# A hybrid decoder layer: 24 gate blocks of the input projection are computed inside the delta rule and the attention

## The edit

The front keeps six places of each step (the two conformer blocks, z, q, k, v) and leaves out the six gates. It keeps h in four token groups, and saves the last group to DRAM. The delta rule and the attention change places, ahead of the conformer norm; the delta rule computes the gates of token groups 0 and 1, the attention those of groups 2 and 3, by a class that issues a few products between their own matmuls. Gates are stored without the sigmoid, and the merges apply it. Both mixers are fully unrolled and write their outputs to DRAM, from where the merges load them. The delta rule's solve is no longer split into halves, its output accumulates in one PSUM bank, and two of its eight banks go to the gates; the attention keeps two score banks in place of four. The masks are built inside the delta rule.

```diff
 def front(...):
+    PLACES = (0, S_CONV, S_Z, S_Q, S_K, S_V)
+    NBLK = SHORT_BLOCKS + KC * len(PLACES)
-    NBLK = SHORT_BLOCKS + KC * STEP
...
+            sp.wait_ge(e["h_lo_done"], NS)
+            sp.dma_start(h_saved[0], c.h_hi[NG - 1][:, :, :].bitcast(F32)).then_inc(h_out, 16)
+            sp.dma_start(h_saved[1], c.h_lo[NG - 1][:, :, :].bitcast(F32)).then_inc(h_out, 16)
...
+class GateStream:
+    BLOCKS = [(j, s) for j in range(KC) for s in range(S_GATE, S_Z)]
+    N = len(BLOCKS)
+    GROUPS = 2 * N
+    PER = 3 * KD
...
+    def high(self, act, f):
...
+        act.wait_ge(self.w_in[f % 2], f // 2 * 16 + 16)
+        if f >= 2:
+            act.wait_ge(self.projected, 2 * f - 2)
+        act.activation(self.w_hi[:, f % 2, :, :], self.raw[:, f % 2, :, :], ACT.Copy).then_inc(self.hi_done, 1)
...
+    def products(self, pe, n):
+        for at in range(self.at, min(self.at + n, self.GROUPS * self.PER)):
+            q, r = divmod(at, self.PER)
+            f, g, p = q // 2, self.groups[q % 2], q // 2 % 2
+            if r == 0:
+                if q % 2 == 0:
+                    pe.wait_ge(self.lo_done, f + 1)
+                if q >= 2:
+                    pe.wait_ge(self.copied, q - 1)
+            k, kind = divmod(r, 3)
+            w = self.w_lo if kind == 2 else self.w_hi
+            h = self.c.h_lo if kind == 1 else self.c.h_hi
+            last = pe.matmul(self.pp[:, q % 2, :], w[:, p, k, :], h[g][:, k, :], start=(r == 0), stop=(r == self.PER - 1))
...
+    def copy(self, act, q):
+        act.wait_ge(self.projected, q + 1)
...
+        act.activation(self.res[:, q % 2, :], self.pp[:, q % 2, :], ACT.Copy).then_inc(self.copied, 1)
+        if q % 2:
+            self.high(act, (q + 3) // 2)
...
+def delta_rule(nc, c, kept, wide, w_blocks, rows_dram, dn_norm, o_dram):
...
+            for r in range(NT + 1):
+                n, t = r, r - 1
+                if t >= 0:
+                    read_state(t)
...
+                gram(n)
+                stream.products(pe, 8)
+                if t >= 0:
+                    new_values(t)
+                turn_a(n)
+                stream.products(pe, 8)
+                turn_v(n)
+                if t >= 0:
+                    use_values(t)
+                stream.products(pe, 8)
+                for l in range(1, LEVELS):
+                    middle(n, l)
+                    stream.products(pe, 6)
+                    outer(n, l)
+                    stream.products(pe, 2)
+                    if l == 4 and t >= 0:
+                        turn_o(t, n)
...
 def forgetting_attention(...):
+        big = ph.ps("big", [P, 2, G])
-        big = ph.ps("big", [P, NG, G])
...
                 for i in range(NT):
+                    if h == 0 and i == 2:
+                        pe.wait_ge(h_in, 32)
+                    stream.products(pe, 4)
                     if i + 1 < NT:
                         score(i + 1)
+                    stream.products(pe, 3)
                     turn_group(i, 0)
                     for s in range(segs[i]):
                         if s + 1 < segs[i]:
                             turn_group(i, s + 1)
+                        stream.products(pe, 4)
                         weigh_group(i, s)
...
 def gated_merge(...):
+            if o_dram is not None:
+                for g in range(NG):
+                    sp.dma_start(oT[:, :, g * G:(g + 1) * G], o_dram.rearrange("h p t -> p h t")[:, :, g * G:(g + 1) * G]).then_inc(o_in, 16)
...
+            def open_gate(p, i):
+                act.wait_ge(gate_in[p], i * 16 + 16)
+                act.activation(gate[:, p, :, :], gate[:, p, :, :], ACT.Sigmoid).then_inc(opened, 1)
...
 def build(nc, a):
+                    delta_rule(nc, c, kept, wide, a["w_blocks"], rows_dram, a["dn_norm"], o_dram[0])
+                forgetting_attention(nc, c, wide, a["w_blocks"], rows_dram, h_saved, o_dram[1])
...
                 conformer_norm(nc, c, oT, wide, a["ln_g"], a["ln_b"])
                 gated_merge(nc, c, oT, wide, a["w_mix"], 2, merged, True)
-                forgetting_attention(nc, c, oT, wide, rows_dram)
-                gated_merge(nc, c, oT, wide, a["w_mix"], 1, merged, False)
-                delta_rule(nc, c, oT, kept, wide, rows_dram, a["dn_norm"])
-                gated_merge(nc, c, oT, wide, a["w_mix"], 0, merged, False)
+                gated_merge(nc, c, oT, wide, a["w_mix"], 1, merged, False, o_dram[1])
+                gated_merge(nc, c, oT, wide, a["w_mix"], 0, merged, False, o_dram[0])
```

More of the change, by code:

```diff
@@ L138, in _ @@
             st.wait()
[L141 to L173, removed]
 def split_products(eng, out, w_hi, w_lo, x_hi, x_lo, n):
@@ L224, in place, with source @@
         def place(n):
-            return divmod(n - SHORT_BLOCKS, STEP)
+            j, at = divmod(n - SHORT_BLOCKS, len(PLACES))
+            return j, PLACES[at]
+        def source(m):
+            if m <= SHORT_BLOCKS:
+                return m
+            j, s = place(m - 1)
+            return 1 + SHORT_BLOCKS + j * STEP + s
         def is_conv(n):
@@ L236, in bank, with half @@
             return pn[:, g, :] if n == 0 else pp[:, g, :]
+        def half(h, s):
+            return h[s // 2][:, :, s % 2 * NW:(s % 2 + 1) * NW]
         def group(n, g):
@@ L390, in high_h @@
                 act.wait_ge(e["h_done"], s + 1)
[L391 removed]
+                act.activation(half(c.h_hi, s), xt[s % XB], ACT.Copy).then_inc(e["h_hi_done"], 1)
             def high_part(m):
@@ L730, in _ @@
             for g in range(NG):
+                if o_dram is not None:
+                    act.wait_ge(o_in, (g + 1) * 16)
                 act.activation(o_hi[:, :, g * G:(g + 1) * G], oT[:, :, g * G:(g + 1) * G], ACT.Copy).then_inc(o_hi_done, 1)
+            def open_gate(p, i):
+                act.wait_ge(gate_in[p], i * 16 + 16)
+                act.activation(gate[:, p, :, :], gate[:, p, :, :], ACT.Sigmoid).then_inc(opened, 1)
+            for p in range(2):
+                open_gate(p, 0)
             with act.Fori(1, KD // 2) as i:
@@ L734, in _ @@
                     high_part(i * 2 + p, p, i)
+                for p in range(2):
+                    open_gate(p, i)
         @block.vector
@@ L781, in _, with make_corner, make_upper @@
             add(KD - 1, 1)
-def forgetting_attention(nc, c, oT, wide, rows_dram):
+def make_corner(pool, st, out, sign):
+    st.did(pool.memset(out[:, :], 0.0))
+    st.wait()
+    st.did(pool.affine_select(out=out[:, :], in_=out[:, :], compare_op=ALU.is_ge, fill=-BIG,
+                              base=0, pattern=[[sign, P]], channel_multiplier=-sign))
+    st.wait()
+def make_upper(pool, st, out):
+    st.did(pool.memset(out[:, :], 1.0))
+    st.wait()
+    st.did(pool.affine_select(out=out[:, :], in_=out[:, :], compare_op=ALU.is_gt, fill=0.0,
+                              base=0, pattern=[[1, P]], channel_multiplier=-1))
@@ new lines, in make_level @@
+def make_level(pool, st, c, l):
+    n = 1 << l
+    for m, row_lo, row_hi, col in ((c.below, n, 2 * n, (n - 1, -1)), (c.above, 0, n, (-n, 1))):
+        st.did(pool.memset(m[:, l, :], 1.0))
+        v = m[:, l, :].rearrange("p (b s) -> p b s", s=2 * n)
+        nb = P // (2 * n)
+        for base, pat, mult in ((-row_lo, [[-2 * n, nb], [0, 2 * n]], 1),
+                                (row_hi - 1, [[2 * n, nb], [0, 2 * n]], -1),
+                                (col[0], [[0, nb], [col[1], 2 * n]], 0)):
+            st.wait()
+            st.did(pool.affine_select(out=v, in_=v, compare_op=ALU.is_ge, fill=0.0, base=base,
+                                      pattern=pat, channel_multiplier=mult))
+    st.wait()
@@ new lines, with __init__, load, low @@
+class GateStream:
[3 more added lines that the diff above has]
+    PER = 3 * KD
+    def __init__(self, ph, c, w_blocks, wide, groups):
+        self.c, self.w_blocks, self.wide, self.groups, self.at = c, w_blocks, wide, groups, 0
+        self.raw = ph.sb("s_raw", [P, 2, KD, P])
+        self.w_hi, self.w_lo = ph.sb("s_w_hi", [P, 2, KD, P], F32R), ph.sb("s_w_lo", [P, 2, KD, P], F32R)
+        self.res = ph.sb("s_res", [P, 2, G])
+        self.pp = ph.ps("s_pp", [P, 2, G])
+        self.w_in, self.stored = ph.sems("s_w_in", 2), ph.sems("s_stored", 2)
+        self.hi_done, self.lo_done, self.projected, self.copied = (ph.sem(f"s_{n}") for n in ("hi_done", "lo_done", "projected", "copied"))
+    def load(self, sp, f):
+        if f >= self.N:
+            return
+        j, s = self.BLOCKS[f]
+        if f >= 2:
+            sp.wait_ge(self.lo_done, f - 1)
+        sp.dma_start(self.raw[:, f % 2, :, :], self.w_blocks[1 + SHORT_BLOCKS + j * STEP + s]).then_inc(self.w_in[f % 2], 16)
+    def high(self, act, f):
+        if f >= self.N:
+            return
+        act.wait_ge(self.w_in[f % 2], f // 2 * 16 + 16)
+        if f >= 2:
+            act.wait_ge(self.projected, 2 * f - 2)
+        act.activation(self.w_hi[:, f % 2, :, :], self.raw[:, f % 2, :, :], ACT.Copy).then_inc(self.hi_done, 1)
```

(182 more changed lines are left out.)

838 lines of the change are left out of this document (463 added, 375 removed).

## What the kernel has to compute

```python
h = rms_norm(x, norm_mix[l])
proj = h @ w_in[l]
(qa, ka, va, za, ba, aa, qb, kb, vb, fb, uc, ga, gb, gc) = jnp.split(proj, split_idx, axis=-1)
qkv = jax.nn.silu(causal_depthwise_conv(jnp.concatenate([qa, ka, va], axis=-1), conv_qkv[l]))
...
oa = gated_delta_rule(qa, ka, va, beta, g_log)
oa = rms_norm(oa, dn_norm[l]) * jax.nn.silu(za.reshape(b, t, H_DN, DV_DN))
ya = oa.reshape(b, t, H_DN * DV_DN) @ w_a[l]
ob = forgetting_attention(...)
yb = ob.reshape(b, t, H_FOX * D_FOX) @ w_b[l]
yc = conformer_conv_module(uc, ...) @ w_c[l]
merged = jax.nn.sigmoid(ga) * ya + jax.nn.sigmoid(gb) * yb + jax.nn.sigmoid(gc) * yc
x = x + merged @ w_out[l]
```

## The kernel as it stood

| what | value |
|---|---|
| median of 3 runs (lowest to highest) | 3926.93 us (3921.22 to 3927.95) |
| profiled execution, its own time | 3926.93 us |
| its span in the trace | 3925.3 us |
| mean granted TensorE clock | 0.94 |
| TensorE busy | 3374.3 us (86%) |
| VectorE, ScalarE, GpSimd busy | 1375.5, 988.0, 600.5 us |
| front | 0 to 1500 us |
| conformer norm and its merge | 1500 to 1640 us |
| attention, its merge | 1640 to 2130, 2130 to 2222 us |
| delta rule, its merge | 2222 to 2732, 2732 to 2836 us |
| output and router, dispatch, experts, combine | 2836 us to the end |
| one convolution pass on VectorE (128x2048), 120 of them | 2621 ns each |
| a 1 MB gate load in a merge, issue to landing | 5.0 us |

### Its profile

One profiled execution on the slowest core, in us unless ns is written; L12 is line 12 of the kernel. 1 busy time (PEld: TensorE's weight loads), 2 busy tenths in 40 slices (PEclk: granted clock), 3 DMA queues, 4 the chain that ended last, 5 costly groups with the idle time before them and its releaser, 6 DMA issues. The chain is left out here.

```text
span 3925.3 us, 44925 instructions
## 1 busy us (share of the span) xinstructions
PE 3374.3 (86%) x15740; PEld 2548.4 (65%) x15741; DVE 1375.5 (35%) x2186; ACT 988.0 (25%) x1685; POOL 600.5 (15%) x489
## 2 busy tenths in 40 slices
PE   5999999999999985888887799997889469999980
PEld 4777888888888863666666688886678334444430
DVE  7445540700704403233333266665222301111116
ACT  3554211111111114144443033333022111111113
POOL 3101110101111100200001311111422220000004
PEclk8999999999999997899989899998999679999995
DMA  2111122121121221301101311121333155797528
GB/s 103 53 52 66 69 78 78 45 90 59 65 83 52 85 93 43 139 1 43 43 11 43 96 47 51 48 60 50 110 114 121 40 231 204 279 345 281 190 113 353
DMA packets 124767, 404.77 MB, mean 103 GB/s; under 512 B 12000, under 2 KB 61168, under 8 KB 102544
## 3 DMA queue, kind: packets, MB, share of 16 engines
q1 hardware_dynamic: 97488, 308.21, 22.7%
q0 software_dynamic: 17952, 61.53, 4.2%
q10 hardware_dynamic: 9216, 33.56, 2.1%
HBM read 284.99 MB, written 118.28 MB: 103 GB/s over the span
## 5 line engine op out<-in xcount | busy, mean ns | idle before, releaser
L180 PE MATMUL front_pp<-h_hi,front_w_hi 128*128 128x512 f32 (+1 forms) x1920 | 754.3, 393 | 27.7 <-POOL h_lo L502 27.7
L181 PE MATMUL front_pp<-h_lo,front_w_hi 128*128 128x512 f32 (+1 forms) x1920 | 750.2, 391 | 0.0
L182 PE MATMUL front_pp<-h_hi,front_w_lo 128*128 128x512 f32 (+1 forms) x1920 | 749.9, 391 | 0.0
L180 PEld LDWEIGHTS front_pp<-h_hi,front_w_hi 128*128 128x128 f32 (+1 forms) x1920 | 361.3, 188 | 107.5 <-POOL h_lo L502 20.4
L181 PEld LDWEIGHTS front_pp<-h_lo,front_w_hi 128*128 128x128 f32 (+1 forms) x1920 | 361.3, 188 | 78.2 <-issue 1.9
L182 PEld LDWEIGHTS front_pp<-h_hi,front_w_lo 128*128 128x128 f32 (+1 forms) x1920 | 361.1, 188 | 77.1
L1846 PE MATMUL moe_pu<-moe_wa,moe_xT 128*128 x832 | 368.4, 596 | 4.8 <-issue 3.0
L506 POOL TENSOR_TENSOR front_w_lo<-front_raw,front_w_hi 128x1024 fp32r<-128x1024 f32 x61 | 169.1, 2771 | 1163.7 <-ACT front_w_hi L397 1163.7
L601 DVE SCALAR_TENSOR_TENSOR front_work<-front_work,front_taps 128x2048 f32<-128x2048 f32 x120 | 314.5, 2621 | 4.3
L1846 PEld LDWEIGHTS moe_pu<-moe_wa,moe_xT 128*128 128x128 f32 x832 | 158.8, 191 | 205.5 <-issue 205.5
L476 ACT ACTIVATE front_work<-front_pp 128x512 f32<-128x512 f32 x160 | 95.8, 599 | 733.9 <-PE front_pp L182 733.9
(11 more groups left out here) (303 smaller groups left out, 4629.4 us busy)
## 6 DMA issues: line engine op xcount, KB each, us to landing
moe_wa<-in_w_dram SPq DMA_DIRECT2D x32, 2048.0 KB, 10.8
wide<-front_work SPq DMA_DIRECT2D x44, 1024.0 KB, 6.2
moe_wb<-in_w_dram SPq DMA_DIRECT2D x32, 1024.0 KB, 7.8
front_raw<-in_w_blocks_dram SPq DMA_DIRECT2D x61, 512.0 KB, 4.1
y_blocks<-moe_y ACTq DMA_DIRECT2D x52, 512.0 KB, 6.1
merge_gate<-wide SPq DMA_DIRECT2D x24, 1024.0 KB, 5.0
kept<-front_work SPq DMA_DIRECT2D x12, 1024.0 KB, 6.2
fox_staged<-wide SPq DMA_DIRECT2D x12, 1024.0 KB, 6.8
```

The source lines that it names most:

```text
L180: eng.matmul(out, w_hi(k), x_hi(k), start=(k == 0), stop=False)
L181: eng.matmul(out, w_hi(k), x_lo(k), start=False, stop=False)
L182: last = eng.matmul(out, w_lo(k), x_hi(k), start=False, stop=(k == n - 1))
```

## Measured

Run time stayed within half a per cent, down by 0.23%.

The kernel takes 3916.3 us after the change (median of 12 runs, 3905.47 to 3923.85), against 3926.8 us before on the same count of runs. The ratio is 0.9977, with a 95% interval of 0.9969 to 0.9985: faster by 0.23%, about 10 us, where 127 us were forecast. The profiled execution is one of the slower of the twelve (3922.73 us); it spans 3921.1 us.

The account below looks back on a forecast made before the run. TensorE was taken to set the pace in front, delta rule and attention. The terms -523 (front), +182 (delta rule), +187 (attention), +22 (later merges) and +5 (saving h) gave -127 us, so 3800 us, range 3715 to 3885 us.

Parts of the forecast that it names:

- the front is set by TensorE: Front: TensorE busy 1423.6 of 1500 us; taking out 24 blocks of 96 products at 0.227 us removes about 523 us.
- saving part of h: Front: saving part of h and reading it back may cost 5 us more.
- The convolution on VectorE: Front: 31 passes per channel block should still hide under the six blocks that stay, 131 us.
- in the delta rule TensorE would be full: Delta rule: with 72 products added, a round needs 41.7 us; the stage takes 692 us, 182 more than before.
- start and tail: Delta rule: about 25 us on top of 667 us for 16 rounds.
- the solver without halves would leave its copies on the path: Delta rule, slower case: products add to waits; a round of 52 us makes the kernel about 3965 us.
- the attention would be TensorE's work: Attention: 396 us of work, 261 us for 1152 products and 20 us of start give 677 us, 187 more.
- The 20 us in which it would not work: Attention: 20 us of start, added to TensorE's work and the gate products.
- the kernel gets faster: Whole kernel: chance 0.90 of faster by over 0.2%, 0.03 of within 0.2%, 0.07 of slower.
- the clock in the attention may rise with fewer gaps: Attention: TensorE's granted clock of 0.90 may rise and give some time back; no size given.
- the two later merges lose 11 us each: Two later merges: loading 4 MB of mixer output and opening gates on ScalarE costs about 11 us each, 22 together.
- most of what leaves the front comes back: Delta rule and attention: each takes half of 2304 products with little idle time to fill, costing 182 and 187 us.

## Afterwards

### Why the prediction was right in the front and the delta rule and wrong in the attention

The forecast was 3800 us, 127 us faster than before; the kernel takes 3916.3 us, 10 us faster, outside the range of 3715 to 3885 us.

- That the front is set by TensorE, and that 24 blocks of 96 products at 0.227 us are worth 523 us there: right. The front falls by 520.4 us, and saving part of h, reckoned at 5 us, does not show apart from that. The convolution on VectorE stays hidden: the products run on to 929 us and the front's phase ends at 938 us. The forecast put the front's end at 1500 us, which took in 42 us of the norm; that did not enter the sum.
- That in the delta rule TensorE would be full, a round take 41.7 us, and start and tail 25 us: right in kind; the stage takes 687.9 us where 692 were reckoned, and grows by 183.0 us where 182 were forecast. That this is so close is in part luck: a round takes 39.9 us, 28 us less over 16 of them, and start and tail take 49 us, 24 us more. What the forecast named as its way to a slower kernel, that the solver without halves would leave its copies on the path, did not come.
- That the attention would be TensorE's work, 396 us of its own and 261 us of products, plus 20 us of start, 677 us and 187 more than before: this is the step that failed. It takes 778.0 us, 302.6 more than before and 116 beyond the forecast growth. The work was sized about right: TensorE is busy for 658.6 us, at a granted clock of 0.91. The 20 us in which it would not work came out at 119.5 us. (Of the 116 us, 15 come from the old attention, taken as 490 us long where it is 475.4.) The sum counted work on TensorE alone and gave no term to the order of the other engines. In the attention the load of a gate block's weights is issued behind the copy of the last finished group, and ScalarE's next order is to round the high part of those weights. In the trace ScalarE does nothing else until they are there, so behind the first two loads, which cost it 19.9 us at the start of the stage, each of 22 loads held it for 4.6 us on average, 100.8 us in all, and behind it the copies of the attention's own transposes. TensorE waited 79.5 us for these, and the clock granted to it stayed at 0.91.
- The main cause is that late load. With the load issued two gate groups earlier, and nothing else changed that gave time, the kernel takes 3787.2 us, 139 us less than before and 129 us less than with the change as it is; the attention falls from 778.0 to 643.0 us. That the new attention is slower in itself is ruled out: without any gates it takes 438.9 us, less than the 475.4 us of the old one.
- That the kernel gets faster, with a chance of 0.90: it does, but the 0.23% hung on an order that the forecast had not looked at. The delta rule loads its gate weights earlier, and ScalarE waits there for only 3 of the 24 loads. With its loads made as late as the attention's, the kernel takes 4151.5 us, slower than before.
- That the clock in the attention may rise with fewer gaps: it stayed at 0.91, because the gaps went to a new wait. With the early load it is 0.98, and the same 3360 instructions are busy for 610.7 us in place of 658.6 us. The late load thus cost 87 us of idle time and 48 us of clock.
- That the two later merges lose 11 us each: 28.2 us together, a term sized 6 us too low. Their first products come 9 and 11 us later behind the phase's first DMA, close to the forecast, and some microseconds more go elsewhere in the stage. The late start is in the main a matter of order: the first weights stood behind 4 MB of mixer output. With the first weights issued ahead of those 4 MB, the first gates right behind them, and the early load, the kernel takes 3763.9 us, 23.3 us less than with the early load alone; 17.5 us of that lie in these two merges.
- That most of what leaves the front comes back, because TensorE is busy there already: right in kind. Without gates the two mixers take 953.5 us and as the change is 1465.9 us, so 520 us of front came back as 512 us. With the early load they take 1332.1 us, and 379 us come back.

The Trainium skill states in "TensorE: Matmul & The Clock Gate" (Architectural detail) that ScalarE and VectorE run their queues strictly first in, first out. The trace agrees: the copy of a finished transpose stood behind a high part that waited 4.24 us for its load.

The Trainium skill describes in "TensorE: Matmul & The Clock Gate" (HAM oscillation — how this bites in real kernels) a matmul kernel that pauses for a DMA again and again and restarts at the lower clock each time. The trace agrees, though here the pause reaches TensorE through ScalarE: behind one the products came every 0.43 us in place of 0.23 us, and without the pauses the granted clock was 0.98 in place of 0.91.

### What to carry to other kernels

Before adding a stream of work to a loop that is already full, follow it on every engine, not only on the one that does the arithmetic: an order that waits for a load can hold all orders behind it on its engine, as on ScalarE here, and what stands behind it may be what the busiest engine needs. Look where the load is issued: if it goes out behind the same engine's last step, its whole latency is on that engine's path. One block earlier, which gained 139 us here in place of 10 us, it asks only that the buffer is free by then. Put small loads that start a phase ahead of large ones in the same queue: with the weights ahead of 4 MB and the first gates behind them, the kernel took 23.3 us less.

### What the runs showed of the hardware

- A stall costs TensorE more than its length: of the 135 us by which the attention got shorter when the weights were loaded earlier, 48 us were busy time of the same 3360 instructions, at a granted clock of 0.98 in place of 0.91.
- The first product behind other matmuls is followed by the next product 0.31 us later; within a run of products the step is 0.23 us. These are the medians over the attention with the early load, which has 286 such short runs. The difference would be about 23 us in all, an estimate from these two steps; no run tested it.
